# The last 512 columns of open experts and gate as two pieces of 256, and closing units whose steps overlap

## The chip, the cores and the metric

The kernel runs on one core of one Trainium2 chip. The metric is the time of one execution on the device in microseconds, the median of several runs. Weights lie in HBM and are brought to SBUF by the core's 16 DMA engines; SyncE (SP in the profile) issues these loads from one in-order queue. All data is float32. A float32 matmul is two TensorE instructions in the trace, and each has a weight load (PEld) beside it.

## The reference

One layer of an encoder with 256 tokens and 2048 columns: a mixer (RG-LRU and windowed attention), then a mixture of 32 experts, of which each token uses two, then a gate. What matters here is the end:

```python
for e in range(N_EXPERTS):
    hdn = jax.nn.silu(t @ w1[e]) * (t @ w3[e])
    out = out + combine[:, e:e + 1] * (hdn @ w2[e])
h = h + out
pe = rmsnorm(p @ w_ple, g_ple)
gate = sigmoid(rmsnorm(h, g_pg) @ w_pg + b_pg)
return h + gate * pe
```

`w2[e]` is 512 x 2048 for each expert, `w_pg` is 2048 x 2048. The gate's matmul needs the columns of h as rows of its contraction, so a block of 128 columns of h is used as soon as the experts have finished it; the RMS of a whole row of h is needed only as a factor afterwards.

## The kernel before, in words

The first 16 experts are done one after the other. The last 16 ("open" experts, four quads of four) are split: their `w1` and `w3` work comes first, and their `w2` work runs over pieces of output columns, so that a piece of h is final early and the gate's matmul on it can begin. `PIECES` is 4, with 512 columns each. Piece 0 is done beside the open experts' `w1` and `w3`. For each later piece i, TensorE runs this loop, written out by hand:

- `gate_unit(i - 1, u)`, eight of them: one of two token tiles by one of four blocks of 512 gate columns, a sum over the four blocks of 128 rows of `w_pg` that belong to piece i - 1. Two PSUM banks alternate. VectorE adds each result to `z` (`add_gate`).
- `w2_piece(i, q)` after gate units 2q and 2q + 1 (after unit 6 alone for q = 3): `hdn @ w2` of one quad for the piece's columns, the four experts in four groups of 32 columns of the TensorE array at once. ScalarE copies the result to `Ys` (`copy_y`).
- `scatter_piece(i, q - 1)`, one quad behind: spreads the results over the tokens and sums them over the quads in PSUM.
- After quad 3: the last scatter, `gate_unit(i - 1, 7)`, then `turn_piece(i)`: VectorE adds the sum to h (`add_piece`), TensorE transposes the piece's blocks of h, and ScalarE and VectorE copy one half each to `hT_pieces`, scaled by `g_pg`. ScalarE also sums the squares of the piece.

After the last piece come nine output units (`OUT_UNITS`: seven of 512 columns, two of 256): the gate units of the last piece. VectorE first makes the RMS factor (with a power on GpSimd) and scales what `z` holds (two steps of 2048 columns, line 1715). Then for each unit u: `out_based(u)` on VectorE takes the unit's PSUM bank into `z` (line 1723) and frees it, ScalarE takes the sigmoid (line 1022), and `out_done(u)` on VectorE multiplies by `pe` (line 1731) and adds h (line 1733); SyncE stores the unit (line 623). Unit u of 2 and more on TensorE waits for `out_based(u - 2)`.

The order of the loads is written out in `piece_loads`: `w_pg` rows of piece i - 1 (four loads of 1 MB, rows of 8 KB), then `w2` of piece i (16 loads of 1 MB, rows of 2 KB: 512 columns), and at the end the four `w_pg` loads of piece 3. `place_pieces` gives each load one of 15 places of 1 MB and the count of `open_used`, a semaphore that TensorE raises as it consumes loads, from which the place is free. SyncE waits for that count and issues the load (lines 605 and 613).

In the trace, line 2361 is a gate unit, 2321 a `w2` unit, 2334 a scatter, 2347 the transposes, 2379 an output unit; on VectorE 1698 is a gate add, 1677 the add to h, 1682 a copy of the turned piece; on ScalarE 1013 is such a copy, 1017 the squares, 992 `copy_y`. Line 1815 is a matmul of the mixer, line 596 the loads of piece 0 of `w2`.

Of the kernel before, what the change touches and what calls it, by code (L numbers as in the profile page):

```python
# [8 lines left out]
P = 128  # L9
ALU = mybir.AluOpType  # L10
# [50 lines left out]
FULL = FULL_QUADS * QUAD  # L61
OPEN = NE - FULL
W13_CHUNKS = 8
PIECES = 4
QUAD_PAIRS = 2 * W13_CHUNKS + 2
QUAD_CHUNKS = 2 * QUAD_PAIRS
OPEN_CHUNKS = OPEN_QUADS * QUAD_CHUNKS
# [93 lines left out]
    return QUAD_CHUNKS * q + in_quad  # L161


def w2_used(i, q, k):

    if i == 0:
        return QUAD_CHUNKS * q + 4 * W13_CHUNKS + k + 1
    return OPEN_CHUNKS + 20 * (i - 1) + 4 * q + k + 1


def w_pg_used(i, kk):

    return OPEN_CHUNKS + 20 * i + 16 + kk + 1


def out_units():
# [8 lines left out]
def piece_loads():  # L185

    order = []
    for i in range(1, PIECES):
        w2_ = [("w2", i, q, k) for q in range(OPEN_QUADS) for k in range(4)]
        w_pg_ = [("w_pg", i - 1, kk, 0) for kk in range(4)]  # L190
        order += w_pg_ + w2_
    return order + [("w_pg", PIECES - 1, kk, 0) for kk in range(4)]


def place_pieces():


    free = {}
    pairs = OPEN_QUADS * QUAD_PAIRS
    for g in range(pairs - PAIRS, pairs):  # L200
        slot = slot_of(2 * g)
        free[slot] = (open_pair_used(g), g // PAIRS + 1)
        free[slot + 1] = (open_pair_used(g), OPEN_QUADS if g % QUAD_PAIRS >= 16 else 0)
    gathered = QUAD_CHUNKS * (OPEN_QUADS - 2) + 4 * W13_CHUNKS
    free[RING] = (gathered, 0)
    for late in (RING + 1, RING + 2):
        free[late] = (gathered + 1, 0)
    placed = {}
    for load in piece_loads():
        what, i, q, k = load  # L210
        place = min(free, key=lambda s: (free[s][0], s))
        after, uses = free[place]
        placed[load] = (place, after, uses + 1)
        free[place] = (w2_used(i, q, k) if what == "w2" else w_pg_used(i, q), uses + 1)
    return placed


# [3 lines left out]
def build(nc, x, p, positions, g_mix, w_in, conv_w, conv_b, w_a, b_a, w_i, b_i, lam, g_q, g_k, sinks,  # L221
          g_out_lru, g_out_attn, w_out, g_moe, w_rg, b_rg, w_re, b_re, w1, w3, w2,
          w_ple, g_ple, g_pg, w_pg, b_pg, out):
    with ExitStack() as ctx:
# [257 lines left out]
        def _(sp_q):  # L482
# [117 lines left out]
            def w2_piece_load(i, q, k):  # L600

                place, after, _ = PLACED["w2", i, q, k]
                e = FULL + QUAD * q
                sp_q.wait_ge(open_used, after)
                sp_q.dma_start(places[place].rearrange("p (e n) -> p e n", e=QUAD),  # L605
                               w2_v[e:e + QUAD, :, k, 512 * i:512 * i + 512].rearrange("e p n -> p e n")
                               ).then_inc(open_loaded[place], 16)

            def w_pg_load(i, kk):

                place, after, _ = PLACED["w_pg", i, kk, 0]
                sp_q.wait_ge(open_used, after)
                sp_q.dma_start(places[place], w_pg_v[:, 4 * i + kk, :]).then_inc(open_loaded[place], 16)

            for what, i, q, k in piece_loads():
                if what == "w2":
# [82 lines left out]
        def _(act):  # L699
# [286 lines left out]
            def copy_y(i, q):  # L986

                m = OPEN_QUADS * i + q
                act.wait_ge(open_used, w2_used(i, q, 3))
                if m >= 2:  # L990
                    act.wait_ge(piece_ps, m - 1)
                act.activation(Ys[:, m % 2, :], ps[:, 4 + m % 2, :], ACT.Copy).then_inc(y_copied, 1)  # L992

            for j in range(OPEN):
                act.wait_ge(open_used, QUAD_CHUNKS * (j // QUAD) + W13_CHUNKS * (j % QUAD + 1))
# [11 lines left out]
            for i in range(PIECES):  # L1007
                if i:
                    for q in range(OPEN_QUADS):
                        copy_y(i, q)  # L1010
                act.wait_ge(turn_ps, 2 * i + 1)
                for kk in range(2):
                    act.activation(hT_pieces[:, i % 2, kk, :], ps[:, 2, T * kk:T * kk + T], ACT.Copy,  # L1013
                                   scale=gain(1, 4 * i + kk)).then_inc(turn_act, 1)
                for t in range(NT):
                    act.wait_ge(ss_ready, 1 + NT * i + t)
                    act.activation(junk_piece, h[:, t, 512 * i:512 * i + 512], ACT.Square,
                                   accum_out=pieces[:, 0, t, i:i + 1]).then_inc(ss_ready, 1)
            for u, (t, at, width, _) in enumerate(OUT_UNITS):
                piece = z[:, t, at:at + width]  # L1020
                act.wait_ge(z_ready, u + 1)
# [4 lines left out]
        def _(dve):  # L1026
# [646 lines left out]
            def add_piece(i):  # L1673
                dve.wait_ge(piece_ps, OPEN_QUADS * (i + 1))
                for t in range(NT):
                    piece = h[:, t, 512 * i:512 * i + 512]
                    dve.tensor_tensor(piece, ps[:, 6 + t, :], piece, ALU.add).then_inc(h_final, 1)

            def copy_turned(i):
                dve.wait_ge(turn_ps, 2 * i + 2)  # L1680
                for kk in range(2, 4):
                    dve.tensor_scalar(hT_pieces[:, i % 2, kk, :], ps[:, 3, T * (kk - 2):T * (kk - 2) + T],
                                      gain(1, 4 * i + kk), None, ALU.mult).then_inc(turn_dve, 1)

            def gate_landed(i, u):
                if u == 7 and i < PIECES - 1:
                    dve.wait_ge(open_used, w_pg_used(i, 3))
                else:
                    dve.wait_ge(gate_ps, 7 * i + u + 1)

# [10 lines left out]
            for i in range(PIECES):  # L1701
# [4 lines left out]
                if i:  # L1706
                    add_gate(i - 1, 7)
                copy_turned(i)
            dve.wait_ge(ss_ready, 1 + 2 * PIECES)
            step(dve.tensor_reduce(ss[:, 0:2], pieces[:, 0, :, :], AX, ALU.add))  # L1710
            mean_squares(3)
            dve.wait_ge(ple_loaded, 48)
# [13 lines left out]
            def out_done(u):  # L1726
# [5 lines left out]
                                              in1=pe[:, t, at:at + width], op0=ALU.mult, op1=ALU.mult))  # L1732
                dve.tensor_tensor(piece, piece, h[:, t, at:at + width], ALU.add).then_inc(out_ready, 1)

            for u in range(len(OUT_UNITS)):
                out_based(u)
                out_done(u)


# [1 line left out]
        def _(pe_):  # L1741
# [563 lines left out]
            def w2_piece(i, q):  # L2305
# [3 lines left out]
                    pe_.wait_ge(open_hdn, QUAD * (q + 1))  # L2309
                if m >= 2:  # L2310
                    pe_.wait_ge(y_copied, m - 1)
                for k in range(4):
                    if i == 0:
                        slot = open_loaded_pair(QUAD_PAIRS * q + 16 + k // 2) + k % 2
                        if k % 2:
                            pe_.wait_ge(open_loaded[slot], 16 * (q + 1))
                        rows = ring[:, slot, :]
                    else:
                        rows = in_place("w2", i, q, k)
                    for e in range(QUAD):  # L2320
                        ins = mm(ps[SLOTS * e:SLOTS * e + SLOTS, 4 + m % 2, :], HDNs[:, QUAD * q + e, k, :],  # L2321
                                 rows[:, 512 * e:512 * e + 512], start=(k == 0), stop=(k == 3))
                    ins.then_inc(open_used, 1)

            def scatter_piece(i, q):
# [5 lines left out]
                elif q == 0:  # L2331
                    pe_.wait_ge(h_final, NT * i)
                for t in range(NT):
                    ins = mm(ps[:, 6 + t, :], Gs[:, q, t, :], Ys[:, m % 2, :], start=(q == 0), stop=(q == OPEN_QUADS - 1))  # L2334
                ins.then_inc(piece_ps, 1)

            def turn_piece(i):

                if i:
                    pe_.wait_ge(turn_act, 2 * i)  # L2340
                    pe_.wait_ge(turn_dve, 2 * i)
                pe_.wait_ge(h_final, NT * (i + 1))
                for half in range(2):
                    for u in range(2):
                        for t in range(NT):
                            k = 4 * i + 2 * half + u
                            ins = pe_.transpose(ps[:, 2 + half, T * u + P * t:T * u + P * t + P], h[:, t, P * k:P * k + P], ident[:, :])
                    ins.then_inc(turn_ps, 1)

            def gate_unit(i, u):  # L2350
# [1 line left out]
                n, t = divmod(u, NT)  # L2352
                v_ = 8 * i + u
                if u == 0:
                    pe_.wait_ge(turn_act, 2 * (i + 1))
                    pe_.wait_ge(turn_dve, 2 * (i + 1))
                if v_ >= 2:
                    pe_.wait_ge(gate_added, v_ - 1)
                for kk in range(4):
                    rows = in_place("w_pg", i, kk, 0)  # L2360
                    ins = mm(ps[:, u % 2, :], hT_pieces[:, i % 2, kk, P * t:P * t + P], rows[:, 512 * n:512 * n + 512],  # L2361
                             start=(kk == 0), stop=(kk == 3))
                    if u == 7:
                        ins.then_inc(open_used, 1)
                if u < 7:
# [2 lines left out]
            def out_unit(u):  # L2368

                t, at, width, bank = OUT_UNITS[u]  # L2370
                if u == 0:
                    pe_.wait_ge(turn_act, 2 * PIECES)
                    pe_.wait_ge(turn_dve, 2 * PIECES)
                pe_.wait_ge(gate_added, min(8 * (PIECES - 1) + u - 1, 8 * (PIECES - 1)))
                if u >= 2:
                    pe_.wait_ge(z_ready, min(u - 1, 6))
                for kk in range(4):
                    rows = in_place("w_pg", PIECES - 1, kk, 0)
                    ins = mm(ps[:, bank, 0:width], hT_pieces[:, (PIECES - 1) % 2, kk, P * t:P * t + P], rows[:, at:at + width],  # L2379
                             start=(kk == 0), stop=(kk == 3))  # L2380
                ins.then_inc(gate_ps, 1)

            pe_.nop().then_inc(scatter_ps, NT)
# [69 lines left out]
```

## Time and profile before

| | us |
|---|---|
| median of 3 runs | 1344.37 (1344.22 to 1345.2) |
| the profiled execution | 1345.24 |
| its span | 1343.1 |
| TensorE busy | 1058.2 (79%) |
| VectorE busy | 390.6 (29%) |
| ScalarE busy | 173.3 (13%) |
| mean granted TensorE clock | 0.906 of full |

The busy shares are means over stages with different limits. In the second half the DMA engines are busy nearly all the time, and HBM read comes to 354 GB/s over the span. The part that the change touches begins behind 1239.5 us, where the loads of the last piece are issued, and ends with the span. In the tables a span's row tells how long each engine was busy in it; PEclk is the TensorE clock that was granted, as a share of 2.4 GHz.

### The profile page before, as it was taken

How to read it: one execution, taken by the hardware profiler on the slowest of the kernel's cores; microseconds unless marked ns; L12 is line 12 of the kernel's file. 1: busy time of each engine (PE TensorE's matmuls, PEld its weight loads, DVE VectorE, ACT ScalarE, POOL GpSimd, SP SyncE). 2: the span in 40 equal slices, each digit the busy share in tenths (PEclk: the TensorE clock that was granted, in tenths of full speed). 3: DMA queues.
4: the chain of work that ended last, by engine and by line, in shares of the span. 5: the costliest groups of instructions: out<-in, count | busy, mean ns of one | idle time of the engine just before them, and what ended most of it. 6: DMA issues, size and time to landing. Idle time of an engine off the chain costs nothing.

```text
span 1343.1 us, 13876 instructions
## 1 busy us (share of the span) xinstructions
PE 1058.2 (79%) x5948; PEld 488.5 (36%) x5948; DVE 390.6 (29%) x528; ACT 173.3 (13%) x336; POOL 33.9 (3%) x42
## 2 busy tenths in 40 slices
PE   8999999999966877665666775667566656899998
PEld 4458886445522322222222232223222212233333
DVE  1778857954421212211122120000000000111116
ACT  1211417113100110000000000000000000110112
POOL 0111000000000020000000000000000000000000
PEclk9999999999988998888888888878788878899999
DMA  9453436476999999999999999999999999999991
GB/s 352 138 197 120 150 130 250 142 271 272 402 419 429 430 432 428 426 428 428 429 431 427 429 423 428 414 429 427 415 427 414 427 427 411 388 394 386 395 348 63
DMA packets 89468, 476.13 MB, mean 355 GB/s; under 512 B 10096, under 2 KB 10496, under 8 KB 67904
## 3 DMA queue, kind: packets, MB, share of 16 engines
q1 hardware_dynamic: 83312, 471.88, 86.3%
q0 software_dynamic: 560, 2.88, 0.6%
q10 hardware_dynamic: 5536, 0.47, 0.4%
q8 instruction: 49, 0.80, 0.2%
q14 instruction: 11, 0.09, 0.0%
HBM read 473.12 MB, written 2.10 MB: 354 GB/s over the span
## 4 chain that ended last, share of the span: by engine, by line
DMA 49%; PE 46%; SPq 2%; DVE 1%; issue 1%; ACT 0%; DVEq 0%
DMA ring<-in_w 49%; PE ps L1815 7%; PE ps L2003 7%; PE ps L2186 6%; PE ps L2266 4%; PE ps L2361 4%; PE ps L1788 4%; PE ps L2321 2%; PE ps L1769 2%; PE ps L2379 2%; PE ps L2152 2%; SPq L605 1%; PE ps L2334 1%; PE ps L2145 1%; SPq L524 1%
## 5 line engine op out<-in xcount | busy, mean ns | idle before, releaser
L2266 PE MATMUL ps<-ring,area 128*32 128x512 f32 x1024 | 160.1, 777 | 126.5 <-DMA ring<-in_w 126.5
L2186 PE MATMUL ps<-ring,area 128*32 128x512 f32 x976 | 145.7, 716 | 111.2 <-DMA ring<-in_w 111.2
L1545 DVE TENSOR_TENSOR h<-ps,h 128x2048 f32<-128x2048 f32 x32 | 73.3, 2292 | 286.6 <-PE ps L2152 286.6
L2266 PEld LDWEIGHTS ps<-ring,area 128*32 128x32 f32 x1024 | 42.2, 136 | 231.9 <-issue 231.9
L2186 PEld LDWEIGHTS ps<-ring,area 128*32 128x32 f32 x976 | 31.3, 121 | 207.8 <-issue 207.4
L1600 DVE TENSOR_TENSOR hT<-area,ps 128x128 f32<-128x128 f32 x16 | 4.6, 288 | 317.2 <-ACT area L1002 317.2
L2230 PE MATMUL ps<-ring,area 128*32 128x512 f32 x496 | 58.2, 610 | 8.4 <-DMA ring<-in_w 8.4
L2145 PE MATMUL ps<-area,hs 128*128 128x128 f32 x512 | 64.3, 279 | 0.6 <-DVE area L1526 0.6
L2321 PE MATMUL ps<-ring,hT 128*32 128x512 f32 x472 | 58.0, 620 | 7.2 <-DMA ring<-in_w 4.2
L2145 PEld LDWEIGHTS ps<-area,hs 128*128 128x128 f32 x512 | 59.6, 192 | 9.9 <-issue 9.9
L1815 PE MATMUL ps<-ring 128*128 128x256 f32 x256 | 56.9, 380 | 0.0
L2361 PE MATMUL ps<-ring,area 128*128 128x512 f32 x112 | 51.9, 595 | 2.0 <-ACT area L1013 2.0
L2003 PE MATMUL ps<-ring,hs 128*128 128x512 f32 x112 | 51.3, 610 | 1.9 <-DVE hs L1362 1.9
L1815 PEld LDWEIGHTS ps<-ring 128*128 128x128 f32 x256 | 48.1, 190 | 6.7 <-issue 0.3
L950 ACT ACTIVATE area<-ps 128x512 f32<-128x512 f32 x16 | 9.6, 597 | 295.3 <-PE ps L2186 295.3
L996 ACT ACTIVATE area<-ps 128x512 f32<-128x512 f32 x16 | 9.6, 597 | 291.7 <-PE ps L2266 291.7
L2152 PE MATMUL ps<-area 32*128 32x512 f32 x256 | 45.8, 793 | 0.0
L1815 PE MATMUL ps<-ring,hT 128*128 128x256 f32 x192 | 42.7, 381 | 0.0
L1815 PEld LDWEIGHTS ps<-ring,hT 128*128 128x128 f32 x192 | 36.1, 190 | 5.5 <-issue 0.8
L2334 PE MATMUL ps<-hT 128*128 128x512 f32 x64 | 32.8, 644 | 0.7 <-ACT hT L992 0.7
L1698 DVE TENSOR_TENSOR area<-ps,area 128x512 f32<-128x512 f32 x16 | 11.1, 692 | 76.0 <-PE ps L2361 76.0
L2003 PEld LDWEIGHTS ps<-ring,hs 128*128 128x128 f32 x112 | 21.8, 195 | 29.7 <-issue 26.7
(334 smaller groups left out, 1097.4 us busy)
## 6 DMA issues: line engine op xcount, KB each, us to landing
ring<-in_w SPq DMA_DIRECT2D x126, 2048.0 KB, 20.7
ring<-in_w SPq DMA_DIRECT2D x63, 1024.0 KB, 14.7
ring<-in_w SPq DMA_DIRECT2D x14, 4096.0 KB, 25.3
ring<-in_w_in SPq DMA_DIRECT2D x28, 1024.0 KB, 10.9
ring<-in_w_out SPq DMA_DIRECT2D x16, 1024.0 KB, 9.6
ring<-in_w_pg SPq DMA_DIRECT2D x11, 1024.0 KB, 15.5
area<-in_w SPq DMA_DIRECT2D x2, 2048.0 KB, 14.9
hs<-in_w SPq DMA_DIRECT2D x4, 1024.0 KB, 14.5
```

The source lines that it names most:

```text
L1545: dve.tensor_tensor(h[:, t, :], ps[:, bank:bank + 4, :].rearrange("p b n -> p (b n)"), h[:, t, :], ALU.add).then_inc(acc_done, 1)
L1788: ins = mm(ps[:, IN_BANKS[i], :], y[:, kk, :], w[:, 512 * kk:512 * kk + 512], start=(kk == 0), stop=(kk == 7))
L1815: ins = mm(out_, y[:, kk, :], w[:, kk, :], start=(opens and kk == 0), stop=(kk == 7), skip_group_check=not opens)
L2003: ins = mm(ps[:, bank, :], y[:, kk, :], w[:, 512 * kk:512 * kk + 512], start=(first and kk == 0), stop=(kk == 3), skip_group_check=not first)
L2145: ins = mm(ps[:, bank, P * (k % 4):P * (k % 4) + P], hs[:, t, k, :], SEL[:, t, :], start=(t == 0), stop=(t == NT - 1))
L2152: ins = mm(ps[:, bank + g, :], G[SLOTS * g:SLOTS * g + SLOTS, t, :], YG[SLOTS * g:SLOTS * g + SLOTS, :], start=True, stop=True)
L2186: ins = mm(ps[SLOTS * g:SLOTS * g + SLOTS, 0, :], XG[:, b, k, SLOTS * e:SLOTS * e + SLOTS], s[:, D_EXP * kk:D_EXP * kk + D_EXP], start=(k ...
L2230: ins = mm(ps[SLOTS * g:SLOTS * g + SLOTS, 3, :], HDN[:, k, :], s[:, 512 * g:512 * g + 512], start=(k == 0), stop=(k == 3))
L2266: ins = mm(ps[SLOTS * g:SLOTS * g + SLOTS, 0, :], XG[:, b, k, SLOTS * e:SLOTS * e + SLOTS], s[:, D_EXP * kk:D_EXP * kk + D_EXP], start=(k ...
L2321: ins = mm(ps[SLOTS * e:SLOTS * e + SLOTS, 4 + m % 2, :], HDNs[:, QUAD * q + e, k, :], rows[:, 512 * e:512 * e + 512], start=(k == 0), sto ...
L2334: ins = mm(ps[:, 6 + t, :], Gs[:, q, t, :], Ys[:, m % 2, :], start=(q == 0), stop=(q == OPEN_QUADS - 1))
L2361: ins = mm(ps[:, u % 2, :], hT_pieces[:, i % 2, kk, P * t:P * t + P], rows[:, 512 * n:512 * n + 512], start=(kk == 0), stop=(kk == 3))
```

## The change

`PIECES` becomes 5, with `WIDTHS = (512, 512, 512, 256, 256)`. For the two short pieces a `w2` load of 1 MB holds two blocks of 128 rows by 256 columns of four experts, brought by two DMAs with rows of 1 KB; there are 8 such loads for each short piece and two `w_pg` loads. Matmuls of `w2` and scatter are 256 columns wide there, gate units and output units behind a short piece sum over two blocks of `w_pg` rows, not four. The turn of a short piece has half the transposes and one copy each on ScalarE and VectorE. The squares of the last 512 columns are summed once, behind piece 4. The order of loads is now: four `w_pg` of piece 2, eight `w2` of piece 3, two `w_pg` of piece 3, eight `w2` of piece 4, two `w_pg` of piece 4. At the end, VectorE does `out_based(u + 1)` before `out_done(u)`.

```diff
-PIECES = 4
+WIDTHS = (512, 512, 512, 256, 256)
+PIECES = len(WIDTHS)
...
+def piece_k(i):
+    return WIDTHS[i] // P
+
+def w2_loads(i):
+    return WIDTHS[i] // 128
...
-        w2_ = [("w2", i, q, k) for q in range(OPEN_QUADS) for k in range(4)]
-        w_pg_ = [("w_pg", i - 1, kk, 0) for kk in range(4)]
+        w2_ = [("w2", i, q, k) for q in range(OPEN_QUADS) for k in range(w2_loads(i))]
+        w_pg_ = [("w_pg", i - 1, kk, 0) for kk in range(piece_k(i - 1))]
...
+                    dst = places[place].rearrange("p (e k n) -> p k e n", e=QUAD, k=2)
+                    for half in range(2):
+                        sp_q.dma_start(dst[:, half, :, :], w2_v[e:e + QUAD, :, 2 * k + half, at:at + 256].rearrange("e p n -> p e n")
+                                       ).then_inc(open_loaded[place], 16)
...
-                for kk in range(2):
+                for kk in range(piece_k(i) // 2):
                     act.activation(hT_pieces[:, i % 2, kk, :], ps[:, 2, T * kk:T * kk + T], ACT.Copy,
...
+                if i == 3:
+                    continue
+                column = min(i, 3)
...
+            out_based(0)
             for u in range(len(OUT_UNITS)):
-                out_based(u)
+                if u + 1 < len(OUT_UNITS):
+                    out_based(u + 1)
                 out_done(u)
...
-                    for e in range(QUAD):
-                        ins = mm(ps[SLOTS * e:SLOTS * e + SLOTS, 4 + m % 2, :], HDNs[:, QUAD * q + e, k, :],
-                                 rows[:, 512 * e:512 * e + 512], start=(k == 0), stop=(k == 3))
+                    width = WIDTHS[i]
+                    rows_k = 512 // width
+                    for part_k in range(rows_k):
+                        k_ = rows_k * k + part_k
+                        for e in range(QUAD):
+                            at = 512 * e + width * part_k
+                            ins = mm(ps[SLOTS * e:SLOTS * e + SLOTS, 4 + m % 2, 0:width], HDNs[:, QUAD * q + e, k_, :],
+                                     rows[:, at:at + width], start=(k_ == 0), stop=(k_ == 3))
...
-                for kk in range(4):
+                for kk in range(piece_k(i)):
                     rows = in_place("w_pg", i, kk, 0)
```

## Rows read from the trace of the kernel before

**Rows 1.** Windows: last piece's loop, output units (busy us per engine).

```profile
core 0: us, PE busy (x) PEld busy (x) DVE busy (x) ACT busy (x) POOL busy (x), PEclk, DMA share, GB/s
1256.04:1307.40 51.36, 50.26 (x210) 18.50 (x211) 6.13 (x9) 3.14 (x7) 0.00 (x0) 1.00 1.00 375
1309.29:1337.70 28.41, 27.96 (x72) 13.49 (x72) 20.43 (x26) 6.52 (x12) 0.72 (x1) 1.00 0.15 56
```

**Rows 2.** Chain of waits behind the last `w2` load (start us, us, what).

```profile
1299.27 1.07 PE ps L2321 x8
1300.34 3.63 PE ps L2334 x8
1303.97 3.43 PE ps L2361 x8
1307.40 0.45 PE ps L2347 x4
...
1309.29 7.11 PE ps L2379 x16
```

**Rows 3.** Chain of waits, one `w2` unit and one scatter, piece 2.

```profile
1182.39 3.57 PE ps L2321 x32
1185.97 1.91 PE ps L2334 x4
```

**Rows 4.** Timeline of VectorE behind the last gate unit (start us, us).

```profile
1307.44 0.69 DVE L1698 TENSOR_TENSOR area<-ps,area 128x512 f32<-128x512 f32 x1 [2.14 <-PE ps L2361]
1308.31 0.88 DVE L1682 TENSOR_SCALAR area<-ps,prmT 128x256 f32<-128x256 f32 x2 [0.18 <-PE ps L2347]
...
1315.97 0.75 DVE L1723 SCALAR_TENSOR_TENSOR area<-ps,rstd,area 128x512 f32<-128x512 f32 x1
1317.42 0.75 DVE L1731 SCALAR_TENSOR_TENSOR area<-area,r_ple 128x512 f32<-128x512 f32 x1 [0.70 <-ACT area L1022]
1318.21 0.69 DVE L1733 TENSOR_TENSOR area<-area,h 128x512 f32<-128x512 f32 x1
1318.82 0.74 DVE L1723 SCALAR_TENSOR_TENSOR area<-ps,rstd,area 128x512 f32<-128x512 f32 x1
...
1338.08 0.48 DVE L1731 SCALAR_TENSOR_TENSOR area<-area,r_ple 128x256 f32<-128x256 f32 x1 [0.48 <-ACT area L1022]
1338.60 0.42 DVE L1733 TENSOR_TENSOR area<-area,h 128x256 f32<-128x256 f32 x1
...
1340.42 0.43 DVE L1733 TENSOR_TENSOR area<-area,h 128x256 f32<-128x256 f32 x1
```

**Rows 5.** Page, costliest groups: matmuls of 256 columns (busy, mean ns).

```profile
L1815 PE MATMUL ps<-ring 128*128 128x256 f32 x256 | 56.9, 380 | 0.0
```

**Rows 6.** Timeline, four weight loads of 32 columns.

```profile
1275.35 0.13 PEld L2321 LDWEIGHTS ps<-ring,hT 128*32 128x32 f32 x4 [0.30 <-issue]
```

**Rows 7.** Timeline of TensorE, first gate unit of piece 2.

```profile
1256.04 1.96 PE L2361 MATMUL ps<-ring,area 128*128 128x512 f32 x4 [1.02 <-ACT area L1013]
```

**Rows 8.** DMA view of 1252 to 1268, 1245 to 1250, 1340.5 to 1343.1.

```profile
DMA packets 2976, 6.21 MB, mean 388 GB/s; under 512 B 96, under 2 KB 96, under 8 KB 2925
...
q1 hardware_dynamic: 2976, 6.21, 104.7%
...
DMA packets 323, 2.06 MB, mean 413 GB/s; under 512 B 32, under 2 KB 32, under 8 KB 84
...
DMA packets 144, 0.13 MB, mean 50 GB/s; under 512 B 16, under 2 KB 144, under 8 KB 144
...
q1 hardware_dynamic: 144, 0.13, 14.8%
```

**Rows 9.** Issues of line 596 on SyncE (ns min/median/max).

```profile
L596 SPq DMA_DIRECT2D ring<-in_w x16: 378/508/11893, 842.0 to 1120.7; - x16
```

**Rows 10.** Timeline of ScalarE, copies of the turned last piece.

```profile
1307.88 0.84 ACT L1013 ACTIVATE area<-ps,prmT 128x256 f32<-128x256 f32 x2 [6.87 <-PE ps L2347]
```

**Rows 11.** Windows around short stalls of TensorE (columns as above).

```profile
1154.00:1159.00 5.00, 1.79 (x16) 0.16 (x8) 0.00 (x0) 0.00 (x0) 0.00 (x0) 0.91 1.05 387
1159.00:1164.00 5.00, 4.95 (x12) 1.72 (x13) 0.00 (x0) 0.60 (x1) 0.00 (x0) 0.50 1.05 387
```

## What I expect, and why

> **What bounds the kernel now.** I read the windows view first, over the stretch that the change touches: from the first gate unit of piece 2 (1256.04 us) to the last one (1307.40 us). TensorE is busy for 50.26 of 51.36 us there, at the full clock, and in the output stage behind it for 27.96 of 28.41 us [rows 1]. Then I read the chain of waits. The last `w2` load stands on it: TensorE goes on with that load's matmuls at 1299.27 [rows 2], which invites the reading that the load queue sets the end. The windows correct this: the queue and TensorE are both full, and TensorE waits for the queue only for moments. Its units say the same. A gate unit takes 3.43 us [rows 2], a `w2` unit 3.57 and a scatter 1.91 [rows 3], two scatters in a row 3.63 [rows 2]. The piece is 8 x 3.43 + 4 x 3.57 + 2 x 1.91 + 3.63 = 49.2 us, so 2.2 us of 51.36 is waiting. Last I read VectorE behind gate unit 7, which ends at 1307.40; call that moment G. `out_based(0)` starts at 1315.97, G + 8.57, and the last add ends at 1340.85 [rows 4]; the span ends at 1343.1, 2.2 us later. So the end is G + 35.7 us, and TensorE works 27.4 us of that on the output units.
>
> The change lets half of those output units, 8 x 1.71 = 13.7 us, run earlier, as gate units of the new piece 3. That pays if TensorE has room earlier. By [rows 1] it has about 2 us.
>
> **Part 1, TensorE before G.** No work is removed: the columns are the same. A half-width `w2` unit keeps what stands above eight steps of 0.43 us, 3.57 - 3.43 = 0.14, so it takes 1.72 + 0.14 = 1.86 us; a scatter takes 0.86 + 0.19 = 1.05; the pair 1.92. That a 256-column step takes half of a 512-column one is seen on line 1815: 56.9 us for 256 instructions, 0.222 each, against 0.214 for half of 0.428 [rows 5]. The weights of four 32-column matmuls load in 0.13 us [rows 6], which fits beside 0.21. Bounds: 0 to 4% of the 22 us of `w2` and scatter work, 0 to 0.9 us; I take 0, since the load row leaves room.
> From 1256.04, the first gate unit of the loop [rows 7]:
> - Piece 3 beside the gate of piece 2: 8 x 3.43 + 4 x 1.86 + 2 x 1.05 + 1.92 = 38.9 us, to 1294.9.
> - One more turn of h. Before, 1307.40 to 1309.29 is 1.89 us [rows 2], ended by VectorE's two copies, 0.88 us from 1308.31 [rows 4]. With one copy of 0.44, begun when its gate add ends (0.73 after G), the gap is 1.26: to 1296.2.
> - Piece 4 beside the gate of piece 3: 8 x 1.715 + 4 x 1.86 + 2 x 1.05 + 1.92 = 25.2 us.
> G is then 1321.4 instead of 1307.4: **+14.0 us**. The 2.2 us of waits are gone, and the new turn and the fixed parts of the short units take them back.
>
> **Part 2, the loads.** In the `w2` stretch the queue moves 388 GB/s in rows of 2 KB, so 1 MB (1.049e6 bytes) takes 2.70 us [rows 8]. Its packets share 104.7% of 16 engines over 16 us: 268 us for 2880 packets of 2 KB, 93 ns [rows 8]. No load here has rows of 1 KB; the nearest row is the last store, 128 packets of 1 KB in 14.8% of 16 x 2.6 us, 48 ns [rows 8]. Two of them are 96 ns, 3% over one of 2 KB. The lower bound is 0 (fewer bytes per packet give no reason for a gain), the upper bound, if a short packet cost as much as a long one, is twice the time, +43 us over 16 loads. I take 0.1 to 0.2 us a load, 16 x 0.2 = 3 us at most, as the store row is near. The last `w2` load lands at 1299.27 before [rows 2]. After, two `w_pg` loads stand ahead of it, 2 x 2.54 us at 413 GB/s [rows 8], so it lands at 1299.3 + 5.1 + 3 = 1307.4. TensorE wants it at G - 4.6 = 1316.8 (its own half of a unit, the pair of scatters, gate unit 7). 9 us lie between: cost **0**, as TensorE covers it. The cover is gone if a load takes over 2.70 + (1316.8 - 1304.4) / 16 = 3.48 us, 300 GB/s.
> SyncE issues 16 DMAs more. An unblocked one of this form takes 0.38 to 0.51 us [rows 9], 8 us in some 45, in order, ahead of the two last `w_pg` loads and long before the stores: 0. The 8 more gate adds on VectorE (0.69 us each [rows 4]) and 4 more short copies on ScalarE lie beside matmuls (VectorE is busy 6.13 of 51.36 us [rows 1]): 0.
>
> [...] A queue that falls behind, by whatever cause, is rival C.
>
> **Part 3, behind G.** The squares and the root work as before, but the turn in front has one ScalarE copy instead of two (0.84 / 2 [rows 10]) and half the transposes: about 0.5 us less. `out_based(0)` starts at G + 8.1 = 1329.5; call it Z. Before, a unit's VectorE step is 2.85 us (1315.97 to 1318.82 [rows 4]), since the sigmoid stands between its steps. With the next unit's first step moved ahead, VectorE has work meanwhile: 0.79 (1317.42 to 1318.21) + 0.61 (to 1318.82) + 0.67 (the first step, 0.75, less 0.08: the 0.69 us add before it is followed after 0.61) = 2.07 us. The first sigmoid still ends at Z + 1.45. The rests begin at 1.45, 3.52, 5.59, 7.66, 9.73, 11.80, then with a short first step (0.41) at 13.6, then the two short units at 15.4 and 16.3, and the last add ends at Z + 17.2, against 24.9 before. With 2.2 us of store the end is Z + 19.4 = **1348.9**.
> The moved step now waits for its own matmul ahead of the last unit's rest. A unit of TensorE takes 1.71 us, under 2.07, so it is ready. One wait is new, though. TensorE does units 0 and 1 by G + 4.7, then waits for a bank until `out_based(0)` is done, Z + 0.9 = G + 9.0: 4.2 us idle. In this trace the clock fell after shorter stalls: with 1.79 us busy in 1154 to 1159 the granted clock was 0.50 in 1159 to 1164 [rows 11], that is 1.2 GHz. There a unit takes 3.43 us, unit 2 is ready at Z + 4.5 instead of Z + 2.85 (+1.7 us), and unit 3, if the clock is still low, costs 1.3 more. I take **+2.2**; bounds 0 and 3.0.
>
> The Trainium skill's page "TensorE: Matmul & The Clock Gate" ("HAM oscillation") says that waits between bursts of matmuls throw the clock back, and [rows 11] agree; without such a rule the sum would be 2.2 us less (rival A).
>
> **Sum.** Against the profiled execution (span 1343.1, 1345.24 in all, 0.9 over the median): +14.0 (G) - 0.5 (G to Z) - 7.7 (Z to end) + 2.2 (clock) = +8.0 us. On the median, 1344.37 + 8.0 = **1352.4 us**.
>
> **Rivals.**
> - A, chance 0.20: the clock holds. 1350.2.
> - B, the other sign, 0.11: the load queue, not TensorE, sets G on both sides, as the chain of waits suggests. Then G follows the last load: 1307.4 + 0.5 + 1.9 + 1.7 = 1311.5, the end is 1311.5 + 8.1 + 19.4 = 1339.0, with the clock's cost 1341.2, and the time 1340.3 to 1342.5. It decides if TensorE's units before G are 10 us shorter in sum than their rows; the 98% of [rows 1] speaks against it.
> - C, 0.05: short loads cost over 3.48 us each. With a short packet halfway between 48 and 93 ns, a load takes 4.1 us, the last one lands at 1299.3 + 5.1 + 16 x 1.4 = 1326.8, G is 4.1 later, and the time is 1330.9 + 27.5 + 2.2 + 1.3 (from span to median) = 1361.9; at the upper bound it is 1382.
> - D, 0.04: the reordering doesn't overlap, because each first step waits for its matmul. 7 x 0.78 = 5.5 us more, 1357.9.
> - Forecast, 0.60: 1352.4.
>
> **How the numbers follow.** Low end: clock holds (-2.2) and no fixed part in short units (8 x 0.14 + 8 x 0.19 = 2.6 at most, of which 2 counted): 1348. High end: clock 3.0, 0.9 of slower columns, 2 us of waits between units that I don't see: 1356. That leaves out B, C and D. About 0.2%, 2.7 us, is what a measurement of this kernel tells from no change. B splits: faster 0.06, same 0.06; all else is slower, 0.88.
>
> **What would show it.** In the trace of after: gate unit 7 of piece 3 near 1321 with TensorE over 95% busy from 1256; no wait for a load of more than 1 us in piece 4; loads done near 1312; an idle stretch of some 4 us on TensorE before the third output unit, with a granted clock near 0.5 behind it; first steps of VectorE 2.1 us apart. I am wrong if TensorE shows idle time before G that the new gate units fill, or if G lies under 1315.

## The result, and the profile after

| | before | after |
|---|---|---|
| median, first comparison | 1344.3 us (1341.52 to 1345.2, 4 runs) | 1351.87 us (1351.07 to 1354.16, 4 runs) |
| ratio | | 1.0064 [1.0048, 1.0080] |
| median, second comparison | 1344.94 us (1343.96 to 1345.59, 15 runs) | 1354.1 us (1351.87 to 1354.37, 5 runs) |
| ratio | | 1.0063 [1.0049, 1.0076] |
| the profiled execution, and its span | 1345.24, 1343.1 | 1351.07, 1349.2 |

The changed kernel is slower by 0.63%, 7.6 us in the first comparison and 9.2 in the second. The forecast was 1352.4. In the kernel after, line 2413 is a gate unit, 2372 a `w2` unit, 2385 a scatter, 2399 the transposes, 2431 an output unit; on VectorE 1742 is a gate add, 1767 `out_based`, 1775 and 1777 the two steps of `out_done`.

First the windows view of the kernel after, from the first gate unit of piece 2 to G, the end of the last gate unit ahead of the last turn, and the two pieces apart (it answers to [rows 1]):

```profile
core 0: us, PE busy (x) PEld busy (x) DVE busy (x) ACT busy (x) POOL busy (x), PEclk, DMA share, GB/s
1255.65:1321.95 66.30, 65.51 (x390) 31.83 (x391) 12.28 (x20) 4.30 (x12) 0.00 (x0) 1.00 0.89 300
1255.65:1295.05 39.40, 39.40 (x210) 18.84 (x211) 5.60 (x9) 2.29 (x7) 0.00 (x0) 1.00 1.06 354
1296.28:1321.95 25.67, 25.67 (x178) 12.75 (x179) 5.59 (x9) 1.53 (x4) 0.00 (x0) 1.00 0.62 213
```

TensorE is busy for all of 39.40 and all of 25.67 us; between them lies only the new turn of h, 1295.05 to 1296.28. The stretch grew from 51.36 to 66.30 us, by 14.9. In the second piece the DMA share is 0.62: the queue runs out of loads while TensorE still works. Next the totals of the waits view, of after and then of before, for the stretch from the loop to the end (engine, line, what it waited for: us in total, times, longest). Of after the longest wait of its matmuls is shown, of before the waits for loads:

```profile
PE ps L2431 <- issue: 3.9, 1, 3.9
```

```profile
PEld ps L2321 <- DMA ring<-in_w: 4.1, 4, 1.9
PE ps L2321 <- DMA ring<-in_w: 1.0, 1, 1.0
```

Before, weight loads and matmuls of `w2` units waited for transfers; after, no line of the view names a transfer. Last, behind G, the timeline of TensorE and that of VectorE in after (start, duration, idle time before it and its end), which answer to [rows 2, 4]:

```profile
1323.17 3.67 PE L2431 MATMUL ps<-ring,area 128*128 128x512 f32 x8 [0.79 <-ACT area L1053]
1330.79 10.95 PE L2431 MATMUL ps<-ring,area 128*128 128x512 f32 x28 [3.94 <-issue]
...
1321.99 0.69 DVE L1742 TENSOR_TENSOR area<-ps,area 128x512 f32<-128x512 f32 x1 [0.96 <-PE ps L2413]
1322.60 0.47 DVE L1726 TENSOR_SCALAR area<-ps,prmT 128x256 f32<-128x256 f32 x1
1325.29 4.61 DVE L1759 SCALAR_TENSOR_TENSOR area<-area,rstd 128x2048 f32<-128x2048 f32 x2 [0.85 <-POOL rstd L689]
1329.94 1.41 DVE L1767 SCALAR_TENSOR_TENSOR area<-ps,rstd,area 128x512 f32<-128x512 f32 x2
1331.39 0.75 DVE L1775 SCALAR_TENSOR_TENSOR area<-area,r_ple 128x512 f32<-128x512 f32 x1
1332.17 0.69 DVE L1777 TENSOR_TENSOR area<-area,h 128x512 f32<-128x512 f32 x1
1332.78 0.75 DVE L1767 SCALAR_TENSOR_TENSOR area<-ps,rstd,area 128x512 f32<-128x512 f32 x1
1333.45 0.74 DVE L1775 SCALAR_TENSOR_TENSOR area<-area,r_ple 128x512 f32<-128x512 f32 x1
...
1334.84 0.74 DVE L1767 SCALAR_TENSOR_TENSOR area<-ps,rstd,area 128x512 f32<-128x512 f32 x1
...
1346.56 0.42 DVE L1777 TENSOR_TENSOR area<-area,h 128x256 f32<-128x256 f32 x1
```

TensorE stands for 3.94 us ahead of the third output unit. On VectorE nothing is idle between its steps: units follow each other at 1334.84 - 1332.78 = 2.06 us, against 2.85 before. From Z, the first `out_based` at 1329.94, to the end of the last add (1346.98) it is 17.04 us, against 24.88 in [rows 4].

The account, execution against execution: the loop +14.94, from G to Z 7.99 against 8.57 (-0.58), from Z to the last add -7.84, from there to the end of the span 2.2 in both, and a start earlier by 0.39. That is +6.1 us, the difference of the spans.

### The profile page after: what moved, and what is told of

It reads as the page before. It is cut to its first block, busy times and chain, and to the rows that moved or that the text cites. A ratio compares the mean times of both kernels' runs of the same rounds, so it can differ in the third digit from the quotient of the medians.

```text
span 1349.2 us, 14205 instructions
## 1 busy us (share of the span) xinstructions
PE 1060.2 (79%) x6088; PEld 495.7 (37%) x6088; DVE 395.3 (29%) x538; ACT 174.1 (13%) x340; POOL 33.9 (3%) x42
## 4 chain that ended last, share of the span: by engine, by line
DMA 44%; PE 37%; issue 15%; DVE 2%; SPq 1%; ACT 0%; POOLq 0%; POOL 0%; DVEq 0%
DMA ring<-in_w 44%; PE ps L1861 7%; PE ps L2049 7%; PE ps L2232 6%; PE ps L2312 5%; PE ps L1834 4%; PE ps L1815 2%; PE ps L2198 2%; PE ps L2191 1%; SPq L557 1%; PE ps L2276 1%; PE ps L2043 1%; PE ps L2131 1%; DVE area L1777 0%; DVE area L1775 0%
## 5 line engine op out<-in xcount | busy, mean ns | idle before, releaser
L2413 PE MATMUL ps<-ring,area 128*128 128x512 f32 x144 | 66.6, 596 | 2.8 <-ACT area L1053 2.8
L2372 PE MATMUL ps<-ring,hT 128*32 128x512 f32 (+1 forms) x584 | 57.8, 533 | 6.4 <-DMA ring<-in_w 3.7
L1742 DVE TENSOR_TENSOR area<-ps,area 128x512 f32<-128x512 f32 x24 | 16.6, 691 | 85.1 <-PE ps L2413 85.1
L2413 PEld LDWEIGHTS ps<-ring,area 128*128 128x128 f32 x144 | 26.9, 190 | 34.1 <-issue 29.8
L2385 PE MATMUL ps<-hT 128*128 128x512 f32 (+1 forms) x80 | 33.6, 553 | 0.7 <-ACT hT L1032 0.7
## 6 DMA issues: line engine op xcount, KB each, us to landing
ring<-in_w SPq DMA_DIRECT2D x14, 4096.0 KB, 25.2
```

Of the source, the lines that this page charges most:

```text
L2372: ins = mm(ps[SLOTS * e:SLOTS * e + SLOTS, 4 + m % 2, 0:width], HDNs[:, QUAD * q + e, k_, :], rows[:, at:at + width], start=(k_ == 0), sto ...
L2385: ins = mm(ps[:, 6 + t, 0:WIDTHS[i]], Gs[:, q, t, :], Ys[:, m % 2, 0:WIDTHS[i]], start=(q == 0), stop=(q == OPEN_QUADS - 1))
```

## The experiments

The start of the stretch lies between 1252.62 and 1258.05 us in the executions shown, for reasons that lie ahead of the change (last section). So where a verdict rests on a few us, stretches within each trace stand beside the medians. "Start" is the first gate unit of piece 2.

### The changed kernel once more

No edit.

> The changed kernel once more, for more executions and a second trace. Theory (TensorE fills the time up to the last gate unit, VectorE the time behind it): 1351 to 1354 us, the first output step of VectorE near 1330 us. On the clock, which the prediction priced at 2.2 us: if the idle stretch of TensorE before the third output unit makes the clock fall in some executions only, the times spread over 2 to 3 us and a trace can show either a granted clock of 1.00 or one near 0.5 behind the idle stretch; if it never falls there, the second trace shows 1.00 as the first did and the spread is that of the kernel before.

Measured: 1354.1 us, as in the table above. Its profiled execution shows what the first one does not. The timeline of TensorE, and the two first steps of VectorE that wait:

```profile
1331.63 13.41 PE L2431 MATMUL ps<-ring,area 128*128 128x512 f32 x28 [3.95 <-issue]
...
1335.42 0.75 DVE L1767 SCALAR_TENSOR_TENSOR area<-ps,rstd,area 128x512 f32<-128x512 f32 x1 [1.72 <-PE ps L2431]
...
1338.13 0.75 DVE L1767 SCALAR_TENSOR_TENSOR area<-ps,rstd,area 128x512 f32<-128x512 f32 x1 [0.58 <-PE ps L2431]
```

The windows view of the same execution (columns as above), and below it the like stretch of the first execution:

```profile
1324.00:1328.00 4.00, 3.67 (x8) 1.41 (x8) 2.20 (x3) 2.13 (x5) 0.72 (x1) 1.00 0.00 0
1328.00:1331.50 3.50, 0.00 (x0) 0.00 (x0) 3.46 (x4) 0.00 (x0) 0.00 (x0) 0.85 0.00 0
1331.50:1335.00 3.50, 3.37 (x4) 1.51 (x5) 2.13 (x4) 1.26 (x2) 0.00 (x0) 0.50 0.12 47
1335.00:1338.00 3.00, 3.00 (x6) 1.27 (x5) 2.10 (x3) 0.63 (x1) 0.00 (x0) 0.62 0.09 33
1338.00:1342.00 4.00, 4.00 (x11) 1.83 (x10) 3.80 (x6) 1.26 (x2) 0.00 (x0) 1.00 0.35 131
```

```profile
1327.00:1330.70 3.70, 0.00 (x0) 0.00 (x0) 3.67 (x4) 0.00 (x0) 0.00 (x0) 1.00 0.00 0
1330.79:1334.00 3.21, 3.21 (x8) 1.54 (x9) 3.14 (x5) 1.62 (x3) 0.00 (x0) 1.00 0.08 31
```

The idle stretch is the same, 3.95 against 3.94 us. Here the granted clock falls during it and is 0.50 behind it, that is 1.2 GHz; there it stays at 1.00. With the low clock VectorE waits 1.72 + 0.58 = 2.30 us for the units 2 and 3, and the last add comes G + 27.51 instead of G + 25.03. So the loss at the clock, forecast at 2.2 us with bounds 0 and 3.0, is 2.3 to 2.5 us in this execution and 0 in the first one.

### The two pieces without the new order at the end

```diff
-            out_based(0)
             for u in range(len(OUT_UNITS)):
-                if u + 1 < len(OUT_UNITS):
-                    out_based(u + 1)
+                out_based(u)
                 out_done(u)
```

> The two pieces of 256 alone, with the closing steps in their old order. Theory: VectorE sets the end behind the last gate unit, and a unit takes 2.85 us there instead of 2.05, so 5.5 to 7 us more than the changed kernel: 1357 to 1359 us. Rival (the closing order doesn't matter, since each first step waits for its matmul): the same as the changed kernel, 1352 us. Rival that the load queue sets the last gate unit: no difference between the two theories here beyond that.

Measured: 1359.6 us (1358.08 to 1360.31, 4 runs), ratio to before 1.0107 [1.0092, 1.0123]; 5.5 us over the changed kernel beside it. VectorE's timeline:

```profile
1332.34 0.75 DVE L1767 SCALAR_TENSOR_TENSOR area<-ps,rstd,area 128x512 f32<-128x512 f32 x1
1333.79 0.75 DVE L1775 SCALAR_TENSOR_TENSOR area<-area,r_ple 128x512 f32<-128x512 f32 x1 [0.70 <-ACT area L1065]
1334.58 0.69 DVE L1777 TENSOR_TENSOR area<-area,h 128x512 f32<-128x512 f32 x1
1335.18 0.74 DVE L1767 SCALAR_TENSOR_TENSOR area<-ps,rstd,area 128x512 f32<-128x512 f32 x1
```

A unit is back at 2.84 us, 0.70 of it a wait for the sigmoid, and from Z (1332.34) to the last add (1355.93) it is 23.59 us, 6.55 more than with the new order. Rival D, that the steps don't overlap, falls. Alone, the two pieces cost 14.7 us. The medians differ by 5.5 us, 1 us less than these stretches, and the clock is a likely reason. It fell behind the idle stretch of this execution too: 0.70 in the first window behind it, which is the last one shown under "The clock" below. Yet no first step of VectorE waits for TensorE here, since a unit comes only every 2.84 us. Against the execution of the changed kernel whose clock fell (19.51 us from Z, 1330.78, to the last add, 1350.29) the gain is 4.08 us, against the one whose clock held 6.55; the medians lie between.

### The new order at the end without the two pieces

The kernel before, with this edit:

```diff
+            out_based(0)
             for u in range(len(OUT_UNITS)):
-                out_based(u)
+                if u + 1 < len(OUT_UNITS):
+                    out_based(u + 1)
                 out_done(u)
```

> The kernel before with the new closing order alone. Theory: the output units are set by TensorE there (3.43 us each), so only the last three units gain: 0.3 to 0.7 us, 1343.7 us. Rival (VectorE's chain of 2.85 us a unit sets the end of the kernel before as well): 5 us, 1339 us.

Measured: 1344.25 us (1340.67 to 1345.62, 11 runs), ratio 0.9994 [0.9985, 1.0003]. The 6.55 us that the order gives behind the two pieces are not there. VectorE's timeline says why:

```profile
1325.00 0.75 DVE L1723 SCALAR_TENSOR_TENSOR area<-ps,rstd,area 128x512 f32<-128x512 f32 x1 [1.30 <-PE ps L2381]
```

The first step of a unit waits 1.30 us for TensorE, which needs 3.43 us for a unit of four blocks. The order saves VectorE time, and here TensorE sets the pace. From G (1308.43) to the last add (1341.31) it is 32.88 us against 33.45 before: 0.57, in the last, small units. So the two halves of the change are not a sum: the pieces make VectorE the bound of the output stage, and only then does the order count.

### Something for TensorE to do in the idle stretch

The changed kernel, with four more matmuls of 512 columns into a bank that nothing reads then:

```diff
+                if u == 2:
+                    for _ in range(4):
+                        mm(ps[:, 5, :], ident[:, :], h[:, 0, 0:512], start=True, stop=True)
```

> The changed kernel with four more matmuls of 512 columns (3.4 us) in the idle stretch of TensorE before the third output unit, into a bank that nothing reads. Theory that the clock falls behind this idle stretch and costs 1.7 to 3 us: faster than the changed kernel by 1 to 2.5 us where it falls every time, by 0.3 to 1 us in the median where it falls in some executions. Rival (VectorE sets the end and the clock holds): the same within 0.3 us.

Measured: 1348.02 us (1347.69 to 1351.95, 5 runs), ratio to before 1.0036 [1.0022, 1.0049], 6.1 us under the changed kernel beside it. TensorE's timeline:

```profile
1323.65 3.60 PE L2482 MATMUL ps<-h,ident 128*128 128x512 f32 x8
1327.76 10.95 PE L2431 MATMUL ps<-ring,area 128*128 128x512 f32 x28 [0.51 <-issue]
```

The idle stretch shrinks to 0.51 us, and the output units take 10.95 us at a granted clock of 1.00. The last add comes G + 25.04 (1318.92 to 1343.96), as in the execution of the changed kernel whose clock held, and 2.5 us earlier than in the one whose clock fell. So of the 6.3 us between the spans of these two executions the matmuls can account for 2.5 at most. The other 3.9 us are not seen behind the start of the stretch: it is at 1252.62 in this execution and at 1256.49 in the other, a difference that arises ahead of all that the edit touches (last section). That the matmuls held the clock is not shown by this one trace, since it also held in one execution without them; it fell in four of the five traced executions with an idle stretch of some 4 us (see "The clock" below).

### Half of the gate work of piece 3 left out

The changed kernel without the first of the two blocks of `w_pg` rows in the eight gate units of piece 3, which are the ones that the change moved ahead of G:

```diff
-                    ins = mm(ps[:, u % 2, :], ...
-                             start=(kk == 0), stop=(kk == piece_k(i) - 1))
-                    if u == 7:
+                    if not half or kk == 1:
+                        ins = mm(ps[:, u % 2, :], ...
+                                 start=(kk == half), stop=(kk == piece_k(i) - 1))
+                    if u == 7 and not half:
...
+                if u == 7 and half:
+                    ins.then_inc(open_used, 2)
```

> The changed kernel with half of the gate's matmuls on piece 3 left out (one of its two blocks of 128 rows), so the output lacks that part. Theory that TensorE's work sets the last gate unit: 8 x 0.86 = 6.9 us less ahead of it, and the end comes 6.9 us earlier, near 1345 to 1347 us, with the loads as they were. Rival that the load queue sets it: no change, 1352 to 1354 us.

Measured: 1346.94 us (1345.13 to 1347.46, 10 runs), ratio to before 1.0020 [1.0008, 1.0031]; 7.2 us under the 1354.1 of the changed kernel, which comes from the second comparison (the kernel before has 1344.94 there and 1344.95 here). From the start (1254.97) to G (1314.40) it is 59.43 us, 6.87 less than the 66.30 of the changed kernel. The work left out is half of 8 x 1.715, 6.86 us. What is taken from TensorE ahead of G comes back in full.

### Half of the short loads left out

The changed kernel, with each short `w2` load bringing two of its four experts (the matmuls stay):

```diff
-sp_q.dma_start(dst[:, half, :, :], w2_v[e:e + QUAD, :, 2 * k + half, at:at + 256]...
+sp_q.dma_start(dst[:, half, 0:2, :], w2_v[e:e + 2, :, 2 * k + half, at:at + 256]...
```

> The changed kernel with only two of four experts in each load of the short pieces, so the matmuls read old data for the other two; TensorE's work is the same. The queue moves 8 of 16 MB less, some 24 us of its time. Theory that TensorE covers the short rows: within 1 us of the changed kernel, 1352 to 1354 us, with the last gate unit at the same time. Rival that the queue sets the last gate unit: faster by 5 us or more, 1347 us or less.

Measured: 1353.2 us (1350.48 to 1354.91, 4 runs), ratio to before 1.0068 [1.0042, 1.0094], the same as the changed kernel. From the start (1257.31) to G (1323.61) it is 66.30 us, to 0.01 us what it is with all the loads. The DMA view of 1265 to 1300 us, packets, bytes and the queue's share of 16 engines:

```profile
DMA packets 5049, 8.26 MB, mean 236 GB/s; under 512 B 320, under 2 KB 4573, under 8 KB 4573
q1 hardware_dynamic: 5048, 8.25, 67.9%
```

The queue has a third of its time free here, and nothing comes earlier. With the experiment before, rival B falls: in the kernel after, TensorE's work sets G and the load queue doesn't.

### Half of the last piece's `w2` loads left out of the kernel before

```diff
-... w2_v[e:e + QUAD, ...
+m = 2 if i == 3 else QUAD
+... [:, 0:m, :] ... w2_v[e:e + m, ...
```

> The kernel before with only two of four experts in each w2 load of the last piece, so the matmuls read old data for the other two. Theory: TensorE waits some 2 us for these loads, and that is all that there is to gain: 1342 to 1343 us. Rival that the load queue sets the end of the kernel before: over 5 us, 1339 us or less.

Measured: 1342.91 us (1339.56 to 1344.96, 10 runs), ratio 0.9991 [0.9979, 1.0003]. The windows view, from the start to G:

```profile
1256.17:1305.81 49.64, 49.64 (x210) 18.80 (x211) 6.13 (x9) 3.14 (x7) 0.00 (x0) 1.00 0.59 219
```

With an idle queue (DMA share 0.59) the loop takes 49.64 us instead of the 51.36 of [rows 1]: 1.7 us is all that the loads cost before, and the 2.0 us between the medians is too little to tell from none. That is the room that TensorE had for 13.7 us of earlier gate work.

### The two short pieces ahead of a long last one

The changed kernel with the short pieces in the middle, so that as much work stays behind G as before:

```diff
-WIDTHS = (512, 512, 512, 256, 256)
+WIDTHS = (512, 512, 256, 256, 512)
...
-                if i == 3:
+                if i == 2:
                     continue
-                column = min(i, 3)
+                column = i - (i > 2)
```

> Pieces of 512, 512, 256, 256, 512: the third piece is split instead of the last, with the new closing order; no gate work is moved ahead of the last gate unit. The short rows now lie ahead of a last load that TensorE waits for. With 0.30 us more for each of 16 loads, as the first trace of the changed kernel shows (349 against 388 GB/s), the last load lands 4.8 us later: the kernel before plus 4.8 less 0.5 for the closing order, 1349 us. If short rows cost nothing on the path: TensorE's extra turn and fixed parts, some 1.9 us, less 0.5 and less the 2.2 us of waits, 1344 us. If the splitting alone is what makes the changed kernel slower: 1352 us.

Measured: 1346.72 us (1342.27 to 1347.65, 10 runs), ratio 1.0013 [1.0000, 1.0027]: +1.8 us, where +4.3 was expected. In the timeline of TensorE its matmuls wait for the last two `w2` loads:

```profile
1300.95 1.06 PE L2372 MATMUL ps<-ring,hT 128*32 128x512 f32 x8 [1.14 <-DMA ring<-in_w]
...
1303.60 1.07 PE L2372 MATMUL ps<-ring,hT 128*32 128x512 f32 x8 [1.58 <-DMA ring<-in_w]
```

From the end of the turn before piece 2 (1201.39; 1201.79 in the kernel before) the last `w2` load comes after 102.2 us instead of 97.5. That is 4.7 us for the 16 short loads that now stand ahead of it, 0.30 each, and here TensorE waits for it. So a short load does cost more, and it costs time only where a wait stands behind it. The expectation was too high because it forgot that gate unit 7, which follows that load, belongs here to a short piece and takes 1.71 us instead of 3.43: G is 3.0 us later relative to the start of that stretch, not 4.7. The 0.8 us that then remain between 2.6 and 1.8 are less than these medians can tell. That this kernel is within 0.3% of the one before, with the same number of pieces, loads and turns, also shows that splitting as such is cheap: the loss comes with moving the work ahead of G.

## Why the prediction was right, point by point

**The bound.** That TensorE and the load queue are both full, and that TensorE's work is what counts, held on both sides: halving the loads gives 1.7 us before and 0 after; halving 13.7 us of moved work gives back 6.87. The chain of waits of [rows 2] named a load, and the loads were worth 1.7 of 51.36 us. The estimate from the sum of the units was 2.2 us; without waits the piece takes 49.64 us, not 49.2.

**G, +14.0 us.** Measured from the same starting point 66.30 us, worked out 65.4. Piece 3 took 39.40 instead of 38.9, the turn 1.23 instead of 1.26, piece 4 25.67 instead of 25.2. The missing 0.9 us is some 0.5 us in each piece. By the starts in the timeline of TensorE it lies in the gate units: the eight of piece 3 take 28.03 us, not 27.44, and those of piece 4 14.29, not 13.72. The short `w2` units take 1.86 us, as worked out, and the scatters 0.25 us a piece less; the last matmul's end adds 0.16. So the upper bound of 0.9 us, which was meant for slower short units, took it in by luck.

**The loads, 0.** The queue's rate with short rows was mis-sized. The DMA view of the kernel after, 1263 to 1270 us, against [rows 8]:

```profile
DMA packets 2457, 2.44 MB, mean 349 GB/s; under 512 B 74, under 2 KB 2457, under 8 KB 2457
...
q1 hardware_dynamic: 2457, 2.44, 109.4%
```

1.049e6 bytes at 349 GB/s take 3.00 us, 0.30 more than 2.70; forecast 0.1 to 0.2. Two readings made the estimate too kind. The window of [rows 8] was not of 2-KB rows alone: 51 of its 2976 packets are 8 KB, so the 93 ns a packet are too high. In a window of the kernel before with 2-KB rows only, 1258 to 1275 us, it reads:

```profile
DMA packets 3311, 6.58 MB, mean 387 GB/s; under 512 B 99, under 2 KB 99, under 8 KB 3311
...
q1 hardware_dynamic: 3311, 6.58, 105.3%
```

That is 105.3% of 16 x 17 us for 3212 packets of 2 KB, 89 ns each. And the store row's 48 ns were a little low: after, 2383 packets of 1 KB share 109.4% of 16 x 7 us, 51 ns each. Two of them are 15% over one of 2 KB, not 3%; the packets overlap more (109.4 against 105.3%), and 11% is left, the 0.30 us.

Off the path it cost nothing, as the limit of 3.48 us said (rival C falls). The last `w2` load, two DMAs, was issued and landed so (source view of line 646, 1299.6 to 1301.4 us):

```profile
L646 SPq DMA_DIRECT2D ring<-in_w x2: 1371/1394/1418, 1298.6 to 1300.1; - x2
DMA to landing us min/median/max: 7.0/7.8/8.6
```

The second of them landed at 1300.1 + 8.6 = 1308.7, 8.6 us before TensorE wanted it at G - 4.6 (forecast 1307.4, and 9 us). From the start of the stretch that is 53.05 us against 43.23 before: 9.8 us later, which is the two `w_pg` loads, 5.1, and 16 x 0.30. The Trainium skill's page "DMA: Bandwidth & Descriptors" ("Anatomy of one DMA — SWDGE (gpsimd) path") puts a fixed part of about 2.0 us on a DMA issued from GpSimd. No run here tests that; of SyncE's DMAs, 16 more in the queue lengthen it by 16 x 0.30 = 4.8 us in all. Rivals B and C count 4.1 us from the last load to G where part 2 counts 4.6; as both fall, nothing hangs on it.

**G to Z, 8.1 us.** 7.99 measured.

**Z to the last add, 17.2 us.** 17.04 measured, with a unit at 2.06 us (worked out 2.07) and without a wait of a first step for its matmul, as long as the clock holds.

**The clock, +2.2 us.** The idle stretch was 3.94 us (forecast 4.2). The size was right in the second execution: 2.30 us of waiting on VectorE, of which the term 1.7 is 1.72 and the term up to 1.3 is 0.58. Three more traces have this idle stretch, and the clock fell in all three. Their windows behind it, with half of the short loads left out (3.95 us idle), with half of the gate work left out (4.11 us) and without the new order (3.95 us):

```profile
1332.40:1336.00 3.60, 3.55 (x5) 1.51 (x6) 2.05 (x3) 1.24 (x2) 0.00 (x0) 0.50 0.17 64
1323.50:1327.00 3.50, 3.48 (x6) 1.48 (x7) 2.71 (x5) 1.21 (x2) 0.00 (x0) 0.65 0.16 59
1333.15:1336.00 2.85, 2.67 (x4) 0.68 (x4) 2.10 (x3) 0.64 (x2) 0.00 (x0) 0.70 0.00 0
```

First steps of VectorE wait 1.71 + 0.29 = 2.00 us for TensorE in the first of these, 0.71 + 0.48 = 1.19 in the second and not at all in the third. So the clock fell in four of five executions, at a price of 0 to 2.3 us. Rival A, 1350.2 us, is what happened in the fifth: the profiled one of after shows a clock of 1.00 throughout, with a span of 1349.2, where the sum without the clock gives 1348.9. Forecast and rival A are thus two outcomes of one kernel. The Trainium skill's page "TensorE: Matmul & The Clock Gate" ("HAM oscillation") has the clock thrown back by such waits: four of these five executions agree, the other, with an idle stretch of the same length, does not.

**What remained.** The first comparison's median, 1351.87 us, is 0.5 us under the forecast, and that close a match is partly luck: it lies between the two outcomes, and executions also differ by a few us ahead of the change, where nothing of it runs. The second comparison's 1354.1 us is 1.7 us over it. Its profiled execution has a span 9.4 us over that of the kernel before, where 8.0 was forecast: 0.9 of the excess is the loop to G, and 0.45 is the later start.

## What to carry to other kernels

A full queue and a full engine look alike in the chain of waits, which names whichever came last; the busy time of the stretch, and halving the loads and the work in turn, tell which of them sets the end. Moving work ahead of the last load pays only as far as the engine that does it stands idle there: 1.7 us here, for 13.7 us of work. An order that lets an engine's steps overlap is worth nothing until that engine is the bound, and once it is, look at what the new bound leaves idle, since a clock that falls there takes part of the gain back; in the one execution traced with spare matmuls in that stretch it held.

## What the runs showed of the hardware

- The same idle stretch of TensorE, 3.94 and 3.95 us behind the same work in the same program, left the granted clock at 1.00 in one execution and brought it to 0.50 in the next. The price was 0 or 2.3 us. With three edited kernels, idle for 3.95 to 4.11 us there, it fell in four of five.
- Loads in rows of 1 KB run at 349 GB/s, those in rows of 2 KB at 387, with the queue full in both cases: 10% less. The short rows also came in twice as many DMAs, and no run tells the two apart.
- Executions differ by 3 to 4 us in a part that no change touched. The windows view of 240 to 340 us shows where the clock does not stay at 1.00: the first line is of the first execution of the changed kernel, the next of the second, the last of the kernel with spare matmuls, which starts the last stage 3 to 4 us earlier than these two and has 1.00 in all of this stretch. As an estimate, 27 us at 0.87 lose 3.5 us. In the ten traced executions the clock falls in this part in nine, all but that last one.

```profile
270.00:300.00 30.00, 29.78 (x69) 13.35 (x70) 15.94 (x15) 2.90 (x8) 1.51 (x5) 0.94 0.71 250
```

```profile
300.00:327.00 27.00, 26.22 (x107) 16.30 (x106) 10.66 (x26) 7.47 (x14) 0.56 (x1) 0.87 0.48 194
```

```profile
270.00:300.00 30.00, 30.00 (x78) 13.69 (x77) 15.21 (x13) 3.98 (x10) 0.00 (x0) 1.00 0.77 278
```

No run here tells why the clock falls there in one execution and holds in another. It is the reason for comparing stretches within a trace when a few us matter.
